# Four weight groups stored chunk by chunk in DRAM instead of row by row

### Which function is being tuned?

```python
def conformer_conv(h, w1, b1, w_dw, b_dw, ln_g, ln_b, w2, b2):
    u = h @ w1 + b1
    a, g = jnp.split(u, 2, axis=-1)
    u = a * jax.nn.sigmoid(g)
    u = depthwise_causal_conv(u, w_dw) + b_dw          # width 31
    u = jax.nn.silu(layer_norm(u, ln_g, ln_b))
    return u @ w2 + b2

def reference(x, c, ada_w, ...):
    c_act = jax.nn.silu(c)
    for i in range(2):
        mod = c_act @ ada_w[i] + ada_b[i]              # 1024 -> 6 * 1024
        sh_m, sc_m, g_m, sh_f, sc_f, g_f = jnp.split(mod, 6, axis=-1)
        h = modulate(rms_norm(x, norm_mix_g[i]), sh_m, sc_m)
        y = conformer_conv(h, ...) if i == 0 else multiscale_pool(h, ...)
        x = x + (1.0 + g_m) * y
        h = modulate(rms_norm(x, norm_ffn_g[i]), sh_f, sc_f)
        x = x + (1.0 + g_f) * (silu(h @ w_gate[i]) * (h @ w_up[i])) @ w_down[i]
    return rms_norm(x, final_g)
```

### Which lines change?

The conditioning blocks 4 to 23, the last block of `w1` and both halves of `w2` are stored in DRAM with the chunk of the inner dimension outermost, [chunk, partition, column], where before one partition's 8 chunks stood side by side. What lands in SBUF is the same, by the same instructions at the same places in the program. One partition's part of a transfer was one run of 16 KB in DRAM. It is now 8 runs of 2 KB for `adak` and `w1k`, and 4 runs of 4 KB for a half of `w2`. The first four conditioning blocks, `w1` 0 to 2 and the feed-forward weights stay as they were.

```diff
-    adaw_d = nc.dram_tensor("adaw", [2, N_ADA_BLK, 128, NCH * ADA_BLK], F32, kind="ExternalInput").ap()
-    w1_d = nc.dram_tensor("w1", [4, 128, NCH * 512], F32, kind="ExternalInput").ap()
+    adaw_d = nc.dram_tensor("adaw", [4, 128, NCH * ADA_BLK], F32, kind="ExternalInput").ap()
+    adak_d = nc.dram_tensor("adak", [2 * N_ADA_BLK - 4, NCH, 128, ADA_BLK], F32, kind="ExternalInput").ap()
+    w1_d = nc.dram_tensor("w1", [3, 128, NCH * 512], F32, kind="ExternalInput").ap()
+    w1k_d = nc.dram_tensor("w1k", [NCH, 128, 512], F32, kind="ExternalInput").ap()
-    w2_d = nc.dram_tensor("w2", [128, NCH * D], F32, kind="ExternalInput").ap()
+    w2_d = nc.dram_tensor("w2", [NCH, 128, D], F32, kind="ExternalInput").ap()
...
                 def ada(i):
-                    L, b = divmod(i, N_ADA_BLK)
-                    src = adaw_d[L, b].rearrange("p (k c) -> p k c", k=NCH)
+                    if i < 4:
+                        src = adaw_d[i].rearrange("p (k c) -> p k c", k=NCH)
+                    else:
+                        src = adak_d[i - 4].rearrange("k p c -> p k c")
...
-                    e.dma_start(out=W1[b], in_=w1_d[b].rearrange("p (k c) -> p k c", k=NCH)).then_inc(d_w1[b], 16)
+                    src = w1k_d.rearrange("k p c -> p k c") if b == 3 else w1_d[b].rearrange("p (k c) -> p k c", k=NCH)
+                    e.dma_start(out=W1[b], in_=src).then_inc(d_w1[b], 16)
...
                     e.dma_start(out=W2[:, a * h:a * (h + 1), :],
-                                in_=w2_d[:, a * h * D:a * (h + 1) * D].rearrange("p (k c) -> p k c", k=a)).then_inc(d_w2[h], 16)
+                                in_=w2_d[a * h:a * (h + 1)].rearrange("k p c -> p k c")).then_inc(d_w2[h], 16)
```

More of the change, by code:

```diff
@@ L1304, in prepare_inputs @@
                                for b in range(N_ADA_BLK)]) for L in range(2)])
+    adaw = adaw.reshape(2 * N_ADA_BLK, 128, -1)
+    adak = np.ascontiguousarray(adaw[4:].reshape(-1, 128, NCH, ADA_BLK).transpose(0, 2, 1, 3))
+    adaw = np.ascontiguousarray(adaw[:4])
     w1 = np.asarray(conv_w1[0], f)
@@ L1310, in prepare_inputs @@
         parts.append(_kmajor(w1[:, pick]).reshape(128, -1))
-    w1l = np.stack(parts)
-    w2l = _kmajor(np.asarray(conv_w2[0], f)).reshape(128, -1)
+    w1l = np.stack(parts[:3])
+    w1k = np.ascontiguousarray(parts[3].reshape(128, NCH, 512).transpose(1, 0, 2))
+    w2l = np.ascontiguousarray(np.asarray(conv_w2[0], f).reshape(NCH, 128, D))
     wdw = np.asarray(conv_wdw[0], f).reshape(KW, NCH * NG, 16)
@@ L1379, in prepare_inputs @@
         pvv[:, PV["mask"]] = 0.0 if k == 0 else 1.0
-        in_maps.append({"x": xl, "pv": pvv, "adaw": adaw, "w1": w1l, "wv": wv, "w2": w2l, "wg": wgl, "wu": wul,
+        in_maps.append({"x": xl, "pv": pvv, "adaw": adaw, "adak": adak, "w1": w1l, "w1k": w1k, "wv": wv, "w2": w2l, "wg": wgl, "wu": wul,
                         "wd": wdl, "pw": pwl, "band": bands[1 if k == 0 else 0]})
```

### What does the profiler show before the change?

How to read it: one execution, slowest core, us unless ns; L and a number is a source line. 1 busy time by engine, 2 the same in 40 slices (tenths; PEclk the granted TensorE clock), 3 DMA queues, 4 the chain that set the end, 5 groups by cost and what they waited for, 6 DMA issues and landing times.

```text
span 1437.8 us, 23864 instructions; the slowest of 8 cores (1418.8 to 1437.8 us)
## 1 busy us (share of the span) xinstructions
PE 1298.7 (90%) x8312; PEld 728.4 (51%) x8312; DVE 767.4 (53%) x1231; ACT 538.3 (37%) x985; POOL 68.4 (5%) x101
## 2 busy tenths in 40 slices
PE   2789797668999999999999979789999999999996
PEld 1435465334555555455555546455555555555552
DVE  2356452565675644344444575777544444445767
ACT  2362286576554311111111666787211111113343
POOL 1000000011220001000000000000000000000000
PEclk9889899678999999999999999899999999999998
DMA  9935775871000405937340012043040401200222
GB/s 193 237 67 82 134 124 97 144 130 31 1 1 1 89 0 81 162 59 126 59 87 1 1 32 57 1 89 69 21 89 1 67 1 24 44 1 1 44 96 96
DMA packets 51025, 94.86 MB, mean 66 GB/s; under 512 B 20448, under 2 KB 42080, under 8 KB 42976
## 3 DMA queue, kind: packets, MB, share of 16 engines
q0 software_dynamic: 17680, 74.51, 28.6%
q1 hardware_dynamic: 33232, 18.83, 5.6%
HBM read 144.11 MB, written 8.39 MB: 106 GB/s over the span
## 4 chain that ended last, share of the span: by engine, by line
PE 74%; DMA 9%; ACT 5%; DVE 4%; issue 4%; SPq 3%; POOL 1%; DVEq 0%; ACTq 0%; POOLq 0%
PE ps L813 20%; PE ps L802 20%; PE ps L828 19%; DMA sb<-adaw 5%; PE ps L788 4%; DMA sb<-sb 3%; PE ps L757 2%; PE ps L760 2%; PE ps L741 2%; SPq L535 2%; DMA sb<-w 1%; PE ps L774 1%; SPq L544 1%; ACT sb L971 1%; DVE sb L1197 1%
## 5 line engine op out<-in xcount | busy, mean ns | idle before, releaser
L1197 DVE SCALAR_TENSOR_TENSOR sb<-ps,sb 128x416 f32<-128x416 f32 (+2 forms) x560 | 347.6, 638 | 40.8 <-PE ps L788 16.9
L802 PE MATMUL ps<-sb 128*128 128x416 bf16 (+2 forms) x1760 | 354.2, 342 | 0.4 <-DVE sb L1191 0.4
L813 PE MATMUL ps<-sb 128*128 128x416 bf16 (+2 forms) x1760 | 353.5, 342 | 0.0
L828 PE MATMUL ps<-sb 128*128 128x416 bf16 (+2 forms) x1760 | 346.3, 337 | 5.2 <-DVE sb L1197 3.3
L1191 DVE TENSOR_TENSOR sb<-ps,sb 128x416 bf16<-128x416 f32 (+2 forms) x220 | 128.3, 583 | 412.0 <-PE ps L813 377.5
L1003 ACT ACTIVATE sb<-ps 128x416 f32<-128x416 f32 (+2 forms) x220 | 112.0, 510 | 569.1 <-PE ps L802 565.3
L813 PEld LDWEIGHTS ps<-sb 128*128 128x128 bf16 x1760 | 169.2, 97 | 145.1 <-issue 4.0
L802 PEld LDWEIGHTS ps<-sb 128*128 128x128 bf16 x1760 | 169.1, 97 | 142.4 <-issue 5.6
L828 PEld LDWEIGHTS ps<-sb 128*128 128x128 bf16 x1760 | 168.9, 97 | 140.1 <-issue 10.3
L921 ACT ACTIVATE sb<-sb 128x416 bf16<-128x416 f32 (+5 forms) x240 | 120.8, 537 | 102.3 <-DVE sb L1197 47.0
L971 ACT ACTIVATE sb<-sb 128x416 bf16<-128x416 f32 (+2 forms) x120 | 85.8, 729 | 49.7 <-DVE sb L1121 49.5
(11 more groups left out here) (69 smaller groups left out, 778.8 us busy)
## 6 DMA issues: line engine op xcount, KB each, us to landing
sb<-adaw POOLq DMA_DIRECT2D x24, 1024.0 KB, 10.7
sb<-wg POOLq DMA_DIRECT2D x8, 1024.0 KB, 8.2
sb<-wu POOLq DMA_DIRECT2D x8, 1024.0 KB, 13.7
sb<-wd POOLq DMA_DIRECT2D x8, 1024.0 KB, 17.6
sb<-x POOLq DMA_DIRECT2D x4, 1664.0 KB, 57.8
sb<-w POOLq DMA_DIRECT2D x6, 1024.0 KB, 23.6
y<-sb SPq DMA_DIRECT2D x3, 1664.0 KB, 5.4
sb<-sb SPq DMA_DIRECT2D x48, 65.5 KB, 3.2
```

Of the source, the lines that this page charges most:

```text
L802: m = e.matmul(cols(pair_banks(s)[0], n), ring[slot_of(L, p)][0][:, kc, fi * 128:(fi + 1) * 128], uv(k, j, kc), start=kc == 0, stop=kc == ...
L813: m = e.matmul(cols(pair_banks(s)[1], n), ring[slot_of(L, p)][1][:, kc, fi * 128:(fi + 1) * 128], uv(k, j, kc), start=kc == 0, stop=kc == ...
L828: m = e.matmul(bank_of(s)[:, :n], ring[slot_of(L, p)][2][:, fi, do * 128:(do + 1) * 128], z[:, fi, :n], start=fi == 0, stop=fi == nf - 1)
L1197: e.scalar_tensor_tensor(xv(k, j, c), cols(bank_of(s), n), gate, xv(k, j, c), ALU.mult, ALU.add).then_inc(dve_x.sem, 1)
```

### What were the times without the change?

| what | before |
|---|---|
| time, median of 3 | 1435.82 us (1432.89 to 1438.37) |
| the profiled execution's own time | 1439.73 us |
| its span on the slowest core, core 3 | 1437.8 us |
| PE (TensorE) busy | 1298.7 us, 90% |
| DMA packets, software queue of GpSimd | 17680, 74.51 MB |
| DMA packets, hardware queue of SyncE | 33232, 18.83 MB |
| chain that ended last: PE, DMA | 74%, 9% |

### What did the forecast say?

TensorE was taken to mostly bound the kernel where the change acts, stalled by convolution waits for moves. Terms of -5, -4 and +1 us took 1436 to 1428 us, range 1417 to 1437 us in 8 cases of 10.

### Did it help?

The edit saved 0.5% of the run time.

The kernel became faster by half a per cent: the ratio of the times after to before is 0.995, with a 95% interval of 0.9927 to 0.9974. On 1435.8 us that is 7 us less. The medians of that comparison, 1433.84 us after and 1439.81 us before (15 runs each), still hold a few executions in which the cores of a die were granted a lower clock, which the ratio leaves out. The profiled execution took 1429.38 us, with a span of 1427.8 us on its slowest core, core 5.

What follows compares the result with a forecast made beforehand.

Steps and rivals of the forecast that it cites:

- the convolution's waits for moves: Convolution: TensorE's products wait 17.6 us in four places for SBUF-to-SBUF moves, 9.4 us in the longest, on the end-setting path.
- a weight packet of 0.1 to 0.2 us: DMA engines beside the convolution: with shorter runs one weight packet should cost about 0.1 to 0.2 us, down from 0.73.
- a larger share for the moves: DMA engines beside the convolution: if engines switch queues by packets, shorter weight packets give moves far more than their 34.9%.
- The sum: Whole kernel: -5 us longest wait, -4 us other three waits, +1 us loads; 1436 - 8 = 1428 us.
- The wait at the start of the convolution: Convolution start: the longest wait for moves falls from 9.4 to about 4 us, counted as -5 us.
- the other 8.2 us: Convolution: the other three waits for moves, 8.2 us together, are halved, counted as -4 us.
- The wait for the second pointwise weights: Second pointwise product: its 4.0 us wait grows by 1 us, because a conditioning block goes ahead in the queue.
- the loads hardly slow down: Weight loads: short runs cost little, since 768 KB pieces in short runs land after 8.0 us, 1024 KB in long after 8.2.
- The way to the other side: Loads beside the convolution: land 4 to 6 us later, moves gain little, kernel 1442 us; slower by over 0.5% given 0.08.

### Why the prediction came out, and the step of it that missed

The main cause of the measured outcome, 0.995 of the time, is the length of the weight packets beside the convolution. In the 36 us from 120 us a weight packet held a DMA engine for 0.73 us before and for 0.126 us after, and the moves issued from 126 to 132 us, as these loads started, landed after 21.4 us before and 9.1 us after on the slowest cores. The waits of the convolution product for its SBUF-to-SBUF moves fell from 16.2 to 8.3 us as a mean of the cores, and TensorE, which takes its work in order, ended the convolution that much earlier: from its first to its last product it took 113.3 us, not 119.6. Two runs separate length from place. With the weights put back to rows, and only cut into the same short runs by gaps of 256 bytes, the kernel took 0.9951; with chunk groups outermost, but runs of 8 KB (4 chunks side by side, 2 for the second pointwise weights), 0.9988.

*What bounds the kernel where the change acts.* The prediction took the convolution's waits for moves as lying on the path that sets the end. That held for the change as a whole: 8 us of waits went, the convolution stage became 6 us shorter, and the kernel 7 us. It left out that the wait also costs clock: in the 4.3 us behind the longest one the granted clock was 0.50, and 20 products of the convolution took 4.46 us in place of 2.38.

*How the queues share the engines.* The prediction expected a weight packet of 0.1 to 0.2 us and a larger share for the moves. It measured 0.126 us. From 132 to 146 us, with packets of both queues at hand, they went one for one before, 296 to 294, and nearly so after, 1532 to 1247, and so the moves' queue got 21.6% of the engines where it had 4.9%; with 8 KB runs it was 588 to 588 and 10.2%. The Trainium skill's page "DMA: Bandwidth & Descriptors", section "Queues, rings and completion order", says that each DMA engine goes round between its queues by packets and drains a whole packet before it switches. The trace agrees on the turns, 296 packets of one queue to 294 of the other, where a packet of the trace is one run. The same page, section "SWDGE vs HWDGE vs iDMA", gives 4096 bytes as a preferred upper size of a packet; the trace before shows 3.15 MB in 432 packets, 7.3 KB each on average, and the measurement decides. One reading behind this step was loose: the 3.1 us for a move where few weights were in the way is a median over moves of which seven took 21.4 us, and it was set against 12.3 us of another kind of move, the moves back.

*The sum.* The wait at the start of the convolution was to go from 9.4 to 4 us and measured 4.1 on the slowest core; the other 8.2 us were to be halved and came to 4.3 (8.4 less 4.1). The wait for the second pointwise weights was to grow by 1 us and grew by 0.7 us on the slowest core, from 2.1 to 3.4 us as a mean of the cores. Forecast were 8 us in all, measured about 7.

*The step that missed.* The prediction said that the loads hardly slow down, and it put the conditioning blocks behind the convolution at nothing. Beside the convolution the loads did slow down: as a mean of the cores the last block of `w1` and the first half of `w2` landed 2.3 and 2.2 us later and the conditioning block 3.9 us later. Its evidence, 8.0 us for feed-forward loads that already go in short runs against 8.2 us, came from other stages of the kernel. And the later blocks cost time: with only the conditioning blocks 4 to 23 in short runs the kernel took 1.0001 of the time, though its waits for moves fell to 9.6 us; with only blocks 4 to 8 short, 0.9967. So the fifteen later blocks (9 to 23) cost about 0.3%, or 4.9 us, in short runs. That the total came out all the same is in part luck: the gains were larger than the waits that were counted. The pointwise weights alone, three transfers, took the kernel to 0.9953, 6.7 us, with 5.1 us less of waits; blocks 4 to 8 alone took off 4.7 us. Added up, as an estimate, these runs give 11.4 us of gain less 4.9 us of cost, 6.5 us, where the sum had 9 us of gain and 1 us of cost; each of the three figures is uncertain by some 2 to 3 us. How the later blocks cost time stays open. In the stage behind the convolution and the second pointwise product TensorE waited 3.4 to 3.5 us for conditioning blocks in the three kernels that had them all in 2 KB runs, and 1.6 to 2.1 us in three that had the later ones in long runs, but 3.4 us in the kernel before as well. GpSimd needs longer to issue each of them (below), but nothing in the traces shows that this is the path.

*The way to the other side.* The prediction's strongest rival had conditioning blocks and pointwise weights land 4 to 6 us later, with little gain for the moves. In the crowd at the start of the convolution the loads did land 2 to 4 us later, the conditioning block after 18.9 us and not 15.1 on the slowest cores; but TensorE did not wait for these loads, and the moves gained.

### What carries over to other kernels?

When large prefetches and small transfers that an engine waits for share the DMA engines, the run length of the prefetch is a way to set how much of the engines the small ones get: here cutting runs from 16 KB to 2 and 4 KB halved the waits of the small ones at the same bytes. Try it first on the loads that run beside the waiting transfers: here three pointwise loads alone gave as much as the whole change (0.9953), and short runs in fifteen later blocks cost about 0.3%. Short runs for the pointwise weights and the conditioning blocks beside the convolution together, with the later blocks left long, were not run. To tell run length from the place in memory, keep the place and cut the runs with a small gap.

### What was not expected of the hardware?

A transfer with 8 runs a partition holds GpSimd longer when it is issued. The rows are the issues of conditioning blocks from 270 to 760 us (duration in ns: least, median, most; first and last start), before on core 3 and after on core 5:

```profile
L583 POOL DMA_DIRECT2D sb<-adaw x13: 528/531/573, 291.2 to 737.7; - x13
```

```profile
L587 POOL DMA_DIRECT2D sb<-adak x13: 873/876/921, 280.1 to 730.8; - x13
```

It is 531 ns for one run a partition and 876 ns for eight. With two runs a partition (chunk groups of 8 KB) it was 710 ns. The transfers themselves took a median of 8.4 us to landing before and 8.8 us after in that stretch.

The evenness of the turns was not expected either: 296 packets of about 7.3 KB against 294 of under 0.5 KB (0.14 MB / 294) in the same 14 us. With runs of 8 KB it was 588 to 588. In these windows the turns did not depend on a packet's size, so the queue of small packets beside one of large packets got a share of the engines that followed from the sizes of the packets.
